# Attention scores of the latent layer from split operands, with the splits made one head pair ahead

## The chip, the cores and the metric

The program runs on one core of one Trainium2 chip as one launch. The metric is device time in microseconds (us). Every time of the profile below comes from one profiled execution; positions in it are us from the start of its span. Engines: TensorE (PE; PEld is its weight load), VectorE (DVE), ScalarE (ACT), GpSimd (POOL), and SyncE (SP), whose queue issues the DMAs of this stage.

## The reference

The program is a small transformer of several layers on 512 tokens of width 1024. Only the first mixer, latent attention with 16 heads, is touched:

```
def mla_mixer(h, pos, w_in, g_qa, w_qb, g_kva, w_kvb, g_q, g_k, w_o):
    proj = h @ w_in
    q_lat, kv_lat, k_rope = ...          # widths 384, 256, 32; k_rope is rotated by position
    q = (rms_norm(q_lat, g_qa) @ w_qb).reshape(B, S, 16, 96)
    kv = (rms_norm(kv_lat, g_kva) @ w_kvb).reshape(B, S, 16, 64 + 64)
    q = concatenate([q[..., :64], rope(q[..., 64:], pos)], axis=-1)
    k = concatenate([kv[..., :64], broadcast(k_rope, 16 heads)], axis=-1)
    v = kv[..., 64:]
    q, k = rms_norm(q, g_q), rms_norm(k, g_k)
    o = softmax(q @ k^T * 96 ** -0.5) @ v          # 16 heads, 512 x 512 scores each, fp32
    return o.reshape(B, S, 1024) @ w_o
```

Beside it, the layers' modulation (shift, scale and gate of every norm) is `silu(c) @ ada_w + ada_b`, with a matrix of 1024 x 6144 for each layer.

## The kernel before

**Pairs and steps.** Heads are worked off in 8 pairs. A pair has 4 steps (t = 0 to 3), one for each tile of 128 queries, so there are 32 steps, n = 0 to 31; n = 4p + t. Every engine has its own in-order program for the same loop over n, and the programs meet at semaphores only. Nothing reorders them: the order in the text is the order on the engine.

**What a step holds.** TensorE: the scores of step n (`scores`, L1365: a nope part qA, kA and a rope part qB, kB, for two heads, which lie on partitions 0 to 63 and 64 to 127), transposes of the probabilities of step n-1 (`turn`, L1377), a piece of the next pair's projections, and the product with the values of step n-1 (`values`, L1388). VectorE takes the maxima of the scores (`maxes`, L1708, L1711) and copies half of the transposes (L1715); ScalarE computes the exponentials (`exps`, L1549) and copies the other half (`turn_out`, L1555).

**The pair ahead.** During pair p, pair p+1 is prepared. At t=0 the keys' nope part is projected, at t=1 the sums of their squares, at t=2 the queries' rope part (`query_rope`), at t=3 the sums of the queries' squares (`query_sums`, L1351, on the sum of two squared parts that VectorE adds, `squares`, L1702), and the next but one pair's nope part (`query_nope`). Projections are in split precision: an fp32 operand is kept as a high part, rounded to the fast format fp32r, and a low part, the rest, and three products (high high, low high, high low; L1313 to L1315) are added. The head weights of pair p+2 are rounded by ScalarE at t=2 (`round_heads`, L1498), and GpSimd subtracts to get their low part (`rest`, L1787). The scores themselves are plain fp32 matmuls.

**The late modulation.** In the same stage two thirds of the first layer's modulation are summed: for each of 8 row blocks k of `ada_w`, two slots of 2048 columns (1 MB each) are loaded into h_free. Slot 0 is GpSimd's: four products with cond (L1796), then four additions (L1800). Slot 1 is VectorE's, in four parts (`late`, L1734): two at step n = 3k + 2 and two at n = 3k + 3, at the end of that step's work. At step 28, the first of the last pair, TensorE waits until both have done all 8 blocks (`late_used0`, `late_used1`) and then sums them (`ada_parts`, L682).

**What orders the loads.** SyncE's queue is in order too: `load(p)` (ten DMAs of head weights, waits for the low part of pair p-2), then `load_late(p-1, 1)`, then `load_late(p-1, 0)`, for p = 2 to 7, and both slots of block 7 last. The two lines that count here:

```
if k >= 1:
    sp.wait_ge(sg[f"late_used{s}"], sg.at(f"late_used{s}", k))
sp.dma_start(self.ada_slot(0, s, 2048), ...).then_inc(sg[f"late_in{s}"], 16)
```

So slot 0 of block k is asked for when GpSimd has finished block k-1, and slot 1 of block k+1 stands behind that wait in the queue. GpSimd's order is `rest(p)`, `late(p-1)` for p = 2 to 7, then `late(7)`.

Of the kernel before, what the change touches and what calls it, by code (L numbers as in the profile page):

```python
# [9 lines left out]
F32 = mybir.dt.float32  # L10
# [9 lines left out]
P = 128  # L20
# [125 lines left out]
class Kernel:  # L146
    def __init__(self, nc, ctx, ins, consts, out):
# [13 lines left out]
        self.h_free = nc.alloc_sbuf_tensor_at("h_free", [P, KT, SEQ], F32, offset=at_hi)  # L161
        self.ring = nc.alloc_sbuf_tensor_at("ring", [P, RING], F32, offset=at_ring)
# [1014 lines left out]
    def mla(self, block, g, layer, narrow):  # L1177
# [20 lines left out]
        sq_a, sq_b, spread = held[:, 4, :], held[:, 5, :], held[:, 6, :]  # L1198
        rk = self.rs[:]
# [71 lines left out]
        def _(pe):  # L1271
# [73 lines left out]
            def query_sums(p):  # L1345
                if p >= PAIRS:
                    return
                pe.wait_ge(sg["q_sq"], sg.at("q_sq", p + 1))
                pe.wait_ge(sg["qB_in"], sg.at("qB_in", p + 1))
                for t in range(TT):  # L1350
                    last = nc.tensor.matmul(self.ps[:, 1, 2 * t:2 * t + 2], sq_a[:, tile(t)], blk[:, 0:P:64], start=True, stop=True)  # L1351
                last.then_inc(sg["q_sums"], 1)

            def scores(n):
                p, t = divmod(n, TT)
                s = p % 2
                if t == 0:
                    pe.wait_ge(sg["qA_in"], sg.at("qA_in", p + 1))
                    pe.wait_ge(sg["qB_in"], sg.at("qB_in", p + 1))
                    pe.wait_ge(sg["kB"], sg.at("kB", p + 1))  # L1360
                if n >= 2:
                    pe.wait_ge(sg["probs"], sg.at("probs", 2 * n - 2))
                for x, (q, k) in enumerate(((qA, kA), (qB, kB))):
                    for h in range(2):
                        last = nc.tensor.matmul(self.ps[:, 2 + 2 * (n % 2) + h, :], q[rows(h), s, tile(t)], k[rows(h), s, :],  # L1365
                                                start=x == 0, stop=x == 1)
                        if x == 1:
                            last.then_inc(sg["scores"], 1)
# [94 lines left out]
        def _(act):  # L1463
# [47 lines left out]

            def key_squares(p):
# [15 lines left out]
            def rope_squares(p):  # L1528
# [3 lines left out]
                act.wait_ge(sg["q_sq"], sg.at("q_sq", p))  # L1532
# [36 lines left out]
            nope_squares(0)  # L1569
            v_out(4)  # L1570
# [3 lines left out]
            v_out(6)  # L1574
            rope_squares(0)
            v_out(7)
            query_roots(0)
            for n in range(STEPS + 1):
# [7 lines left out]
                if t == 0:  # L1586
                    key_squares(p + 1)
# [14 lines left out]
        def _(v):  # L1602
# [95 lines left out]
            def squares(p):  # L1698
                if p >= PAIRS:
                    return  # L1700
# [2727 lines left out]
```

## Time and profile before

| | us |
|---|---|
| median of 3 runs (lowest, highest) | 3328.61 (3326.34, 3331.56) |
| the profiled execution | 3330.1 |
| its span | 3327.8 |
| TensorE busy | 3171.1 (95%) |
| VectorE / ScalarE / GpSimd busy | 1915.7 / 1253.0 / 1289.4 |
| the 32 steps of attention | 162.6 to 375.8 |

The first scores of the pairs 0 to 7 start at 162.6, 187.5, 217.8, 243.1, 270.3, 297.5, 322.8 and 346.1 us. A pair takes 23 to 30 us, so the stage is 6% of the span. A row's duration is that of one instruction or of a merged run of like ones ("x8"); a matmul's duration includes its way through the array, so matmuls that follow each other overlap in the rows, and their cost on the engine is the distance of their starts. One fp32 matmul counts as two instructions in the profile.

### The profile page before, as it was taken

The page shows a single profiled execution, that of the slowest core. Times are in us where ns is not written, and L with a number is a line of the kernel's source. Part 1 is how long each engine was busy: PE and PEld are TensorE (multiplying, and loading weights), DVE is VectorE, ACT ScalarE, POOL GpSimd, SP SyncE. Part 2 cuts the span into 40 slices and gives each one's busy share as a digit, 9 for nine tenths or more (in the row PEclk, how much of TensorE's full clock was granted, in tenths as well). Part 3 has the DMA queues.
Part 4 walks back from the last instruction along what each step waited for, and adds up shares of the span by engine and source line. Part 5 has one row for each costly group of instructions (what it writes and reads, how often), then busy time and mean ns, then how long its engine had stood idle before and what let it go on. Part 6 is the DMA issues. An engine that isn't in the chain of part 4 may idle for free.

```text
span 3327.8 us, 61540 instructions
## 1 busy us (share of the span) xinstructions
PE 3171.1 (95%) x24750; PEld 2430.3 (73%) x24750; DVE 1915.7 (58%) x2441; ACT 1253.0 (38%) x2219; POOL 1289.4 (39%) x734
## 2 busy tenths in 40 slices
PE   7999899999999999999999998888899999999999
PEld 3455688887767767788887876666688888488887
DVE  6377475554454555656456685555466555854444
ACT  4355331224545555531233534333322224242223
POOL 0244344445655544344444432100245444044444
PEclk9999999999999999999999999898999999999999
DMA  8133145443434333245443221000155343023332
GB/s 315 53 96 112 60 165 172 164 169 109 118 90 118 106 92 107 72 143 188 147 175 114 80 72 46 10 14 20 34 198 198 129 163 105 19 89 95 98 98 89
DMA packets 284681, 369.17 MB, mean 111 GB/s; under 512 B 63368, under 2 KB 212396, under 8 KB 274220
## 3 DMA queue, kind: packets, MB, share of 16 engines
q1 hardware_dynamic: 280106, 355.22, 33.7%
q10 hardware_dynamic: 4354, 10.83, 0.8%
q8 instruction: 159, 2.61, 0.3%
q14 instruction: 62, 0.51, 0.0%
HBM read 353.39 MB, written 12.58 MB: 110 GB/s over the span
## 4 chain that ended last, share of the span: by engine, by line
PE 62%; issue 15%; DVE 9%; POOL 7%; DVEq 3%; ACT 2%; DMA 1%; POOLq 0%; ACTq 0%; SPq 0%
PE ps L567 10%; PE ps L568 10%; PE ps L571 10%; POOL w_lo L555 5%; PE ps L2108 2%; PE ps L2109 2%; PE ps L2110 2%; PE ps L2138 1%; PE ps L2140 1%; PE ps L2139 1%; PE ps L1277 1%; PE ps L2148 1%; PE ps L1365 1%; PE ps L3112 1%; PE ps L3114 1%
## 5 line engine op out<-in xcount | busy, mean ns | idle before, releaser
L555 POOL TENSOR_TENSOR w_lo<-w_raw,w_hi 128x1024 fp32r<-128x1024 f32 x288 | 715.6, 2485 | 981.2 <-ACT w_hi L546 981.2
L567 PE MATMUL ps<-h_hi,w_hi 128*128 128x512 f32 x2304 | 899.5, 390 | 9.7 <-DVE h_lo L977 3.7
L568 PE MATMUL ps<-h_hi,w_lo 128*128 128x512 f32 x2304 | 897.6, 390 | 0.0
L571 PE MATMUL ps<-h_lo,w_hi 128*128 128x512 f32 x2304 | 821.6, 390 | 0.0
L546 ACT ACTIVATE w_hi<-w_raw 128x1024 fp32r<-128x1024 f32 x288 | 305.5, 1061 | 1060.1 <-PE ps L571 1055.9
L567 PEld LDWEIGHTS ps<-h_hi,w_hi 128*128 128x128 f32 x2304 | 433.3, 188 | 104.2 <-issue 6.5
L571 PEld LDWEIGHTS ps<-h_lo,w_hi 128*128 128x128 f32 x2304 | 433.2, 188 | 90.4
L568 PEld LDWEIGHTS ps<-h_hi,w_lo 128*128 128x128 f32 x2304 | 433.4, 188 | 89.4
L2032 POOL TENSOR_TENSOR w_lo<-w_raw,w_hi 128x512 fp32r<-128x512 f32 x208 | 269.9, 1311 | 321.3 <-ACT w_hi L2301 317.9
L977 DVE TENSOR_TENSOR h_lo<-big,h_hi 128x512 fp32r<-128x512 f32 x100 | 243.5, 2435 | 227.6 <-ACT h_hi L546 227.5
L730 DVE SCALAR_TENSOR_TENSOR big<-yT,cond,big 128x2048 f32<-128x2048 f32 x63 | 179.2, 2845 | 87.2 <-DMA yT<-in_ada_w 86.8
L2301 ACT ACTIVATE w_hi<-w_raw 128x512 fp32r<-128x512 f32 x204 | 126.1, 627 | 184.2 <-PE ps L2110 98.7
L2108 PE MATMUL ps<-h_hi,w_hi 128*128 128x512 f32 x368 | 159.3, 433 | 7.3 <-DVE dil_h_lo L2438 6.6
L3063 POOL TENSOR_TENSOR w_lo<-w_raw,w_hi 128x512 fp32r<-128x512 f32 x70 | 95.8, 1372 | 152.9 <-ACT w_hi L2986 152.9
L2110 PE MATMUL ps<-dil_h_lo,w_hi 128*128 128x512 f32 x368 | 146.4, 398 | 0.0
L2109 PE MATMUL ps<-h_hi,w_lo 128*128 128x512 f32 x368 | 146.3, 398 | 0.0
L2712 DVE TENSOR_SCALAR tmp<-ps,cols 128x512 f32<-128x512 f32 x44 | 35.6, 810 | 140.6 <-PE ps L571 134.9
L3628 POOL TENSOR_TENSOR w_lo<-w_raw,w_hi 128x512 fp32r<-128x512 f32 x16 | 20.2, 1278 | 236.5 <-ACT w_hi L3999 236.5
L2340 ACT ACTIVATE tmp<-big 128x128 f32<-128x128 f32 (+1 forms) x192 | 81.9, 428 | 78.9 <-DVE big L2474 40.5
L3112 PE MATMUL ps<-h_hi,w_hi 128*128 128x512 f32 x248 | 99.9, 403 | 4.5 <-DVE big L3438 2.4
L3114 PE MATMUL ps<-h_lo,w_hi 128*128 128x512 f32 x248 | 97.3, 392 | 0.0
L3113 PE MATMUL ps<-h_hi,w_lo 128*128 128x512 f32 x248 | 97.3, 392 | 0.0
(556 smaller groups left out, 5246.6 us busy)
## 6 DMA issues: line engine op xcount, KB each, us to landing
w_raw<-in_mlp_w SPq DMA_DIRECT2D x128, 512.0 KB, 3.6
yT<-in_ada_w SPq DMA_DIRECT2D x56, 1024.0 KB, 5.9
w_raw<-in_dil_w_in SPq DMA_DIRECT2D x192, 256.0 KB, 3.1
w_raw<-in_ffn_w_up SPq DMA_DIRECT2D x176, 256.0 KB, 3.0
w_raw<-in_ffn_w_down SPq DMA_DIRECT2D x44, 512.0 KB, 3.6
h_free<-in_ada_w SPq DMA_DIRECT2D x18, 1024.0 KB, 5.0
w_raw<-in_ab_w_in SPq DMA_DIRECT2D x70, 256.0 KB, 2.9
yT<-in_ada_w SPq DMA_DIRECT2D x32, 512.0 KB, 6.1
```

The source lines that it names most:

```text
L546: return self.nc.scalar.activation(dst, src, ACT.Copy)
L555: self.nc.gpsimd.tensor_tensor(self.w_lo[:, s, :], self.w_raw[:, s, :], self.w_hi[:, s, :].bitcast(F32), ALU.subtract).then_inc(sg["w_spli ...
L567: self.nc.tensor.matmul(out, w_hi, h_hi, start=start, stop=False)
L568: self.nc.tensor.matmul(out, w_lo, h_hi, start=False, stop=False)
L571: return self.nc.tensor.matmul(out, self.w_hi[:, s, lo:lo + P], self.h_lo[:, h, :], start=False, stop=stop)
L730: last = self.nc.vector.scalar_tensor_tensor(dst, src, self.cond[:, b, k:k + 1], dst, ALU.mult, ALU.add)
L977: nc.vector.tensor_tensor(self.h_lo[:, j, :], rhs(n), self.h_hi[:, j, :].bitcast(F32), ALU.subtract)\
L2032: nc.gpsimd.tensor_tensor(quarter(self.w_lo, n), quarter(self.w_raw, n), quarter(self.w_hi, n).bitcast(F32), ALU.subtract).then_inc(sg["w_ ...
L2108: nc.tensor.matmul(self.ps[:, bank, :], w_hi, self.h_hi[:, k, :], start=k == 0, stop=False)
L2109: nc.tensor.matmul(self.ps[:, bank, :], w_lo, self.h_hi[:, k, :], start=False, stop=False)
L2110: last = nc.tensor.matmul(self.ps[:, bank, :], w_hi, h_lo[:, k, :], start=False, stop=k == KT - 1)
L3112: nc.tensor.matmul(self.ps[:, i % 2, :], w_hi, self.h_hi[:, k, :], start=k == 0, stop=False)
```

## The change

Each of the four operands of the scores (qA, kA, kB, qB, of both heads) gets a high part, copied with rounding by ScalarE (`high_part`), and a low part, subtracted by GpSimd (`low_part`), which lies over the operand itself. The high parts have two buffers, one in the ring, one in the large work buffer. A step's scores are then 12 fp32r matmuls for 4 fp32 matmuls (8 instructions). They wait for all four low parts of the pair. VectorE's addition of the squares goes; `query_sums` makes 8 matmuls of the two parts instead of 4 of their sum. GpSimd's late modulation is cut in two, products and additions, with the low parts and `rest` between them. SyncE's program is the same, row for row.

```
             def query_sums(p):
...
+                for t in range(TT):
+                    for x, part in enumerate((sq_a, sq_b)):
+                        last = nc.tensor.matmul(self.ps[:, 1, 2 * t:2 * t + 2], part[:, tile(t)], blk[:, 0:P:64],
+                                                start=x == 0, stop=x == 1)
...
             def scores(n):
                 if t == 0:
-                    pe.wait_ge(sg["qA_in"], sg.at("qA_in", p + 1))
-                    pe.wait_ge(sg["qB_in"], sg.at("qB_in", p + 1))
-                    pe.wait_ge(sg["kB"], sg.at("kB", p + 1))
+                    pe.wait_ge(sg["qk_lo"], sg.at("qk_lo", 4 * (p + 1)))
...
+                for x, (q, k, q_lo, k_lo) in enumerate(((QA, KA, qA_lo, kA_lo), (QB, KB, qB_lo, kB_lo))):
+                    q_hi, k_hi = high[s][:, q, :], high[s][:, k, :]
+                    for y, (a, b) in enumerate(((q_hi, k_hi), (q_lo[:, s, :], k_hi), (q_hi, k_lo[:, s, :]))):
+                        for h in range(2):
+                            last = nc.tensor.matmul(self.ps[:, 2 + 2 * (n % 2) + h, :], a[rows(h), tile(t)], b[rows(h), :],
+                                                    start=x == 0 and y == 0, stop=x == 1 and y == 2)
...
+            def high_part(p, kind, src, made):
+                act.wait_ge(sg[made], sg.at(made, p + 1))
+                nc.scalar.activation(high[p % 2][:, kind, :], src[:, p % 2, :], ACT.Copy).then_inc(sg["qk_hi"], 1)
...
                 if t == 0:
+                    high_part(p + 1, QA, qA, "qA_in")
...
                 elif t == 2:
+                    high_part(p + 1, KA, kA, "kA")
                     rope_squares(p + 1)
+                    high_part(p + 1, KB, kB, "kB")
                     round_heads(p + 2)
+                    high_part(p + 1, QB, qB, "qB_in")
...
-            def squares(p):
-                v.wait_ge(sg["qA_sq"], sg.at("qA_sq", p + 1))
-                nc.vector.tensor_tensor(sq_a, sq_a, sq_b, ALU.add).then_inc(sg["q_sq"], 1)
...
+            def late_products(k):
+                pool.wait_ge(sg["late_in0"], sg.at("late_in0", 16 * (k + 1)))
+                for c in parts:
+                    last = nc.gpsimd.tensor_tensor(total_late[:, c] if k == 0 else slot[:, c], slot[:, c], cond, ALU.mult)
+                if k == 0:
+                    last.then_inc(sg["late_used0"], 1)
...
+            def late_sums(k):
+                if k == 0:
+                    return
+                for c in parts:
+                    last = nc.gpsimd.tensor_tensor(total_late[:, c], slot[:, c], total_late[:, c], ALU.add)
+                last.then_inc(sg["late_used0"], 1)
+            def low_part(p, n, kind, src, lo):
+                pool.wait_ge(sg["qk_hi"], sg.at("qk_hi", 4 * p + n + 1))
+                nc.gpsimd.tensor_tensor(lo[:, s, :], src[:, s, :], high[s][:, kind, :].bitcast(F32), ALU.subtract)\
+                    .then_inc(sg["qk_lo"], 1)
...
-            late(0)
-            for p in range(2, PAIRS):
-                rest(p)
-                late(p - 1)
-            late(KT - 1)
+            for p in range(PAIRS):
+                late_products(p)
+                low_part(p + 1, 0, QA, qA, qA_lo)
+                low_part(p + 1, 1, KA, kA, kA_lo)
+                low_part(p + 1, 2, KB, kB, kB_lo)
+                rest(p + 2)
+                low_part(p + 1, 3, QB, qB, qB_lo)
+                late_sums(p)
```

GpSimd, one turn of its loop in the middle of the stage, before (L1787 is the head weights' low part, L1796 the late products, L1800 the late additions):

```order
L1787 TENSOR_TENSOR head_w_lo<-big,head_w_hi 128x512 [waits head_hi]
L1787 TENSOR_TENSOR head_w_lo<-big,head_w_hi 128x512
L1796 TENSOR_TENSOR h_free<-h_free,cond 128x512 [waits late_in0]
L1796 TENSOR_TENSOR h_free<-h_free,cond 128x512 x3
L1800 TENSOR_TENSOR ring<-h_free,ring 128x512 x4
```

And now (L1828 is a low part, L1801 the head weights' low part, L1811 the products, L1820 the additions; y_lo holds the queries' low parts):

```order
L1811 TENSOR_TENSOR h_free<-h_free,cond 128x512 [waits late_in0]
L1811 TENSOR_TENSOR h_free<-h_free,cond 128x512 x3
L1828 TENSOR_TENSOR y_lo<-yT,qk_hi_860 128x512 [waits qk_hi]
L1828 TENSOR_TENSOR kA_lo<-big,qk_hi_860 128x512 [waits qk_hi]
L1828 TENSOR_TENSOR kB_lo<-big,qk_hi_860 128x512 [waits qk_hi]
L1801 TENSOR_TENSOR head_w_lo<-big,head_w_hi 128x512 [waits head_hi]
L1801 TENSOR_TENSOR head_w_lo<-big,head_w_hi 128x512
L1828 TENSOR_TENSOR y_lo<-yT,qk_hi_860 128x512 [waits qk_hi]
L1820 TENSOR_TENSOR ring<-h_free,ring 128x512 x4
```

The additions, which free slot 0, have moved from right behind the products to behind the low part of the next pair's rope queries.

ScalarE, from the exponentials of step t=2 to those of t=3, before (L1533 is the rope queries' square, L1498 the rounding of head weights, L1555 `turn_out`):

```order
L1549 ACTIVATE tmp,big<-ps,big 128x512 [waits turned,maxes] x2
L1533 ACTIVATE yT<-ps 128x512 [waits q_sq,qB_full]
L1498 ACTIVATE head_w_hi<-big 128x1024 [waits qB_full,head_w1]
L1555 ACTIVATE tmp<-ps 128x512 [waits turned]
L1549 ACTIVATE tmp,big<-ps,big 128x512 [waits turned,maxes] x2
```

And now (L1524 is a high part, L1547 the square, L1506 the rounding, L1569 `turn_out`):

```order
L1563 ACTIVATE tmp,big<-ps,big 128x512 [waits turned,maxes] x2
L1524 ACTIVATE qk_hi_859<-big 128x512 [waits kA]
L1547 ACTIVATE yT<-ps 128x512 [waits q_sums,qB_full]
L1524 ACTIVATE qk_hi_859<-big 128x512 [waits kB]
L1506 ACTIVATE head_w_hi<-big 128x1024 [waits qB_full,head_w1]
L1524 ACTIVATE qk_hi_859<-yT 128x512 [waits qB_in]
L1569 ACTIVATE tmp<-ps 128x512 [waits turned]
```

Three high parts now stand ahead of `turn_out`, which had one square and one rounding ahead of it.

## Rows read from the trace of the kernel before

**Rows 1.** TensorE in order of time, pair 4: start us, us, line, operands, count.

```profile
270.28 1.99 PE L1365 MATMUL ps<-big,yT 64*128 64x512 f32 x8
...
288.24 1.99 PE L1365 MATMUL ps<-big,yT 64*128 64x512 f32 x8
...
290.15 0.66 PE L1377 MATMUL ps<-c_ident,tmp 128*128 128x128 f32 x4
...
292.69 1.05 PE L1351 MATMUL ps<-c_blk,yT 128*128 128x2 f32 x8 [1.89 <-DVE yT L1702]
...
293.61 0.48 PE L1313 MATMUL ps<-lat_hi,head_w_hi 128*128 128x512 f32 x1
...
293.92 0.39 PE L1314 MATMUL ps<-lat_hi,head_w_lo 128*128 128x512 f32 x1
...
297.46 1.99 PE L1365 MATMUL ps<-big,yT 64*128 64x512 f32 x8
```

**Rows 2.** Groups by shape, TensorE, 165 to 385 us: count, busy us, mean ns, idle before.

```profile
L1351 PE MATMUL ps<-c_blk,yT 128*128 128x2 f32 x56 | 7.1, 248 | 7.2 <-DVE yT L1702 7.2
```

**Rows 3.** TensorE in order of time, start of the program.

```profile
56.16 1.49 PE L294 MATMUL ps<-points,table 128*64 128x512 bf16 x12
```

**Rows 4.** ScalarE in order of time, pair 4, steps 2 and 3.

```profile
283.27 0.58 ACT L1555 ACTIVATE tmp<-ps 128x512 f32<-128x512 f32 x1
...
286.56 0.78 ACT L1549 ACTIVATE tmp<-ps,big 128x512 f32<-128x512 f32 x1 [0.62 <-DVE big L1711]
...
287.33 0.58 ACT L1533 ACTIVATE yT<-ps 128x512 f32<-128x512 f32 x1
...
287.81 1.05 ACT L1498 ACTIVATE head_w_hi<-big 128x1024 fp32r<-128x1024 f32 x1
...
288.76 0.59 ACT L1555 ACTIVATE tmp<-ps 128x512 f32<-128x512 f32 x1
```

**Rows 5.** Groups by shape, ScalarE, 165 to 385 us.

```profile
L546 ACT ACTIVATE h_hi<-hT 128x512 fp32r<-128x512 f32 x2 | 1.2, 619 | 0.0
```

**Rows 6.** Groups by shape, GpSimd, 155 to 385 us.

```profile
L1800 POOL TENSOR_TENSOR ring<-h_free,ring 128x512 f32<-128x512 f32 x28 | 38.6, 1412 | 1.0
...
L1787 POOL TENSOR_TENSOR head_w_lo<-big,head_w_hi 128x512 fp32r<-128x512 f32 x12 | 17.4, 1474 | 81.1 <-ACT head_w_hi L1498 81.1
```

**Rows 7.** SyncE's queue in order of time.

```profile
185.84 0.82 SPq L1246 DMA_DIRECT2D h_free<-in_ada_w  x2
...
275.58 2.68 SPq L1241 DMA_DIRECT2D big<-in_mla_w_qb  x4
...
281.46 0.49 SPq L1241 DMA_DIRECT2D big<-in_mla_w_kvb  x1
```

**Rows 8.** GpSimd in order of time.

```profile
193.32 4.04 POOL L1796 TENSOR_TENSOR h_free<-h_free,cond 128x512 f32<-128x512 f32 x4 [11.22 <-DMA h_free<-in_ada_w]
...
334.33 4.04 POOL L1796 TENSOR_TENSOR h_free<-h_free,cond 128x512 f32<-128x512 f32 x4 [5.09 <-DMA h_free<-in_ada_w]
```

**Rows 9.** VectorE in order of time, rows of pairs 4 and 5.

```profile
281.67 1.41 DVE L1734 SCALAR_TENSOR_TENSOR ring<-h_free,cond,ring 128x512 f32<-128x512 f32 x2
...
295.96 0.69 DVE L1668 COPY yT<-ps 128x512 f32<-128x512 f32 x1 [0.94 <-PE ps L1315]
...
301.94 1.41 DVE L1734 SCALAR_TENSOR_TENSOR ring<-h_free,cond,ring 128x512 f32<-128x512 f32 x2
...
319.82 2.94 DVE L1734 SCALAR_TENSOR_TENSOR ring<-h_free,cond,ring 128x512 f32<-128x512 f32 x2
```

**Rows 10.** TensorE in order of time, last pair.

```profile
346.10 1.99 PE L1365 MATMUL ps<-big,yT 64*128 64x512 f32 x8
...
350.29 1.07 PE L682 MATMUL ps<-ring,c_ones 128*32 128x512 f32 x8
...
365.84 1.12 PE L1377 MATMUL ps<-c_ident,tmp 128*128 128x128 f32 x4
```

**Rows 11.** Stretch: us, busy by engine, granted clock, DMA share, GB/s.

```profile
350.00:373.00 23.00, 18.91 (x148) 10.86 (x143) 8.50 (x20) 10.03 (x22) 0.00 (x0) 0.93 0.14 46
```

More of the change, by code:

```diff
@@ L1198, in mla @@
         sq_a, sq_b, spread = held[:, 4, :], held[:, 5, :], held[:, 6, :]
+        qA_lo, qB_lo = self.y_lo[:, 0:2, :], self.y_lo[:, 2:4, :]
+        kA_lo, kB_lo = split("kA_lo", 5376, [2, SEQ]), split("kB_lo", 6400, [2, SEQ])
+        high = [nc.alloc_sbuf_tensor_at("qk_hi_0", [P, 4, SEQ], F32R, offset=self.at_ring), split("qk_hi_1", 7936, [4, SEQ])]
+        QA, KA, KB, QB = range(4)
         rk = self.rs[:]
@@ L1347, in query_sums @@
                     return
-                pe.wait_ge(sg["q_sq"], sg.at("q_sq", p + 1))
+                pe.wait_ge(sg["qA_sq"], sg.at("qA_sq", p + 1))
+                pe.wait_ge(sg["qB_sq"], sg.at("qB_sq", p + 1))
                 pe.wait_ge(sg["qB_in"], sg.at("qB_in", p + 1))
                 for t in range(TT):
-                    last = nc.tensor.matmul(self.ps[:, 1, 2 * t:2 * t + 2], sq_a[:, tile(t)], blk[:, 0:P:64], start=True, stop=True)
+                    for x, part in enumerate((sq_a, sq_b)):
+                        last = nc.tensor.matmul(self.ps[:, 1, 2 * t:2 * t + 2], part[:, tile(t)], blk[:, 0:P:64],
+                                                start=x == 0, stop=x == 1)
                 last.then_inc(sg["q_sums"], 1)
@@ L1357, in scores @@
                 if t == 0:
-                    pe.wait_ge(sg["qA_in"], sg.at("qA_in", p + 1))
-                    pe.wait_ge(sg["qB_in"], sg.at("qB_in", p + 1))
-                    pe.wait_ge(sg["kB"], sg.at("kB", p + 1))
+                    pe.wait_ge(sg["qk_lo"], sg.at("qk_lo", 4 * (p + 1)))
                 if n >= 2:
                     pe.wait_ge(sg["probs"], sg.at("probs", 2 * n - 2))
[L1363 to L1368, printed above, removed]
+                for x, (q, k, q_lo, k_lo) in enumerate(((QA, KA, qA_lo, kA_lo), (QB, KB, qB_lo, kB_lo))):
[4 more added lines that the diff above has]
+                                                    start=x == 0 and y == 0, stop=x == 1 and y == 2)
+                            if x == 1 and y == 2:
+                                last.then_inc(sg["scores"], 1)
             def turn(n, h):
@@ L1569, in _ @@
             nope_squares(0)
+            high_part(0, QA, qA, "qA_in")
             v_out(4)
@@ L1574, in _ @@
             v_out(6)
+            high_part(0, KA, kA, "kA")
             rope_squares(0)
+            high_part(0, KB, kB, "kB")
             v_out(7)
+            high_part(0, QB, qB, "qB_in")
             query_roots(0)
@@ L1586, in _ @@
                 if t == 0:
+                    high_part(p + 1, QA, qA, "qA_in")
+                if t == 0:
                     key_squares(p + 1)
@@ L1746, in _ @@
             rope_in(0)
-            squares(0)
             for n in range(STEPS + 1):
@@ L1755, in _ @@
                     key_nope_in(p + 1)
-                elif t == 3:
-                    squares(p + 1)
                 if n < STEPS:
```

25 lines of the change are left out of this document (14 added, 11 removed).

## The prediction

> **What bounds the kernel now.** I read the busy shares first: TensorE is busy for 95% of the span, so time is won or lost where TensorE waits or works longer. Then TensorE in order of time through one pair of heads: in pair 4 its blocks follow each other without a hole, except for 1.89 us in front of the query sums [rows 1]. Over seven pairs this hole comes to 7.2 us, in four of them [rows 2]. So TensorE bounds the stage with small gaps, and ScalarE, GpSimd and the loads matter only where they come late. They are therefore read next, each against the moment at which it is wanted. I count from S, the start of a pair's first scores (270.28 in pair 4, 297.46 in pair 5).
>
> **The scores on TensorE.** A step's scores hold it for 1.91 us (288.24 to 290.15) [rows 1]. The new block has 12 single-pass matmuls. One alone costs 0.31 down to 0.23 us (the distance of starts, 293.61, 293.92, 294.15) [rows 1], so 12 in a row would take 2.76. But the two heads lie on different halves of the array. The nearest rows for single-pass matmuls that run side by side are the 12 of the program's start, also 512 columns, though halved by columns and in bf16: 12 took 1.49 us, the last one's way through the array included [rows 3]. Six slots of 0.23 make 1.38. The sums of squares load as many weights of 128 columns with almost nothing to stream, 0.13 each (8 in 1.05) [rows 1], which gives 1.57. I take 1.42, between the first two: 0.5 us less a step. The ends are 1.3 (the 1.49 without the last one's way) and 2.76.
> The Trainium skill ("TensorE: Matmul & The Clock Gate", LDWEIGHTS) says that a weight load takes time by its columns and not by its rows, columns / 1.2 ns. By it the half-height loads of the scores are no cheaper than full ones, 107 ns each, and 12 make 1.28 us: it speaks against any gain beyond that. The 0.13 us of the sums of squares agrees with it roughly; no row here has a half-height load that binds.
>
> **Query sums.** 8 more matmul instructions, 1.05 us more per pair. The wait for VectorE's addition goes: 7.2 us in all. What is late next is ScalarE.
>
> **ScalarE.** Each high part is a copy of 512 columns, 0.62 us [rows 5]. The one at t=0 has slack. Those of t=2 and t=3 stand ahead of `turn_out`, which TensorE's second group of transposes awaits. The two score blocks before t=2 bring 1.0 us. The third brings nothing by itself, since its transposes already started as `turn_out` ended (283.27 plus 0.58) [rows 4]. So the exponentials of t=2, before at S+16.3 (286.56), start at S+15.3 and end with their accumulator read at S+16.05. Then three high parts, the square (0.58), the rounding (1.05) and `turn_out` (0.59) follow [rows 4]: 1.86+2.22 = 4.1, end at S+20.15. TensorE has finished its scores at S+18.4 and waits 1.8 us. With 0.5 of transposes and 2.1 of query sums it is at the projection at S+22.7, and from there to the next S it needs 3.85 (293.61 to 297.46) [rows 1]: a pair of 26.6 us. Before it was 27.2 where the sums waited 1.9, and 25.3 where they did not (two of pairs 0 to 5). So -0.6 x 4 + 1.3 x 2 = +0.2; pair 6 has no rounding and comes out even; the last pair, with nothing to prepare, wins 4 x 0.5 = 2.0; the first scores come 1.0 later, by the longer query sums. Together -0.8 us. The PE saving of 16 us is thus nearly used up, and that is before the late modulation.
>
> **GpSimd and slot 0.** Four low parts and two halves of the head weights come per pair, 1.45 us each (1474 ns, to fp32r), four additions 1412 ns each [rows 6]. The keys' high part is there at S+16.65. Low part KA ends at 18.1, KB at 19.55, the head weights at 22.5, QB at 23.95. The next scores (26.6) don't wait for it. But the late additions now come behind it, end at S+29.6, 3.0 us into the next pair, and only then is slot 0 free. Before, they followed the products at once.
>
> **What stands behind that wait on SyncE.** Slot 0 of block k-1, then ten loads of head weights, which take 6.4 us to issue (275.58 to 281.95) [rows 7], then slot 1 of block k, which lands 5.1 us later (GpSimd waited 5.09 for such a load with nothing beside it; with both slots in flight 6.7, issued by 186.66, used at 193.32) [rows 7, 8]. So slot 1 of block k lands 3.0+6.4+5.2 = 14.6 us into pair k-1. VectorE wants it at step 3k+2:
> - Blocks up to 4: at t=2 or later, S+18 for block 4: in time.
> - Block 5, t=1 of pair 4: before at S+11.4 (281.67) [rows 9], less 1.0: 10.4. VectorE stands still 4.2 us.
> - Block 6, t=0 of pair 5: before at S+4.5 (301.94) [rows 9], less 0.5: 4.0. It stands 10.6.
> - Block 7, t=3 of pair 5, before at S+22.4 (319.82) [rows 9]. No head weights are left to load; both slots are issued 3.0 us into pair 6 and land at 9.7. VectorE then has its two parts (1.2 each beside a busy GpSimd) and a copy (0.69) [rows 9] before the maxima, at 12.8 and not 1.5: 11.3 us.
> VectorE is in order; behind the waiting multiply-add stand the maxima and its half of the transposes, and behind those ScalarE and TensorE. Each is a delay of the whole stage.
> - Block 8, GpSimd's last: pair 6 has no head weights to subtract and takes 23.3, so its additions end at 26.7, S7+3.3. The load takes 5.1, the products 4.0 [rows 8], the additions 5.7 plus issue: 18.2. TensorE wants it at step 28, before 4.2 after S (346.10, 350.29) [rows 10], now 3.7: 14.5 us more.
> Sum 4.2+10.6+11.3+14.5 = 40.6 us. Bounds: each landing may be 1 us earlier or 2 later, and VectorE had some idle time in these steps: 33 to 48.
>
> **The clock.** After its idle time in the last pair TensorE ran at 1.2 GHz for a while: four transposes took 1.12 where they take 0.66 [rows 1, 10], and the granted clock of that stretch was 0.93 [rows 11]. Four new waits of 4 to 14 us let me expect more such stretches. The transposes lost 0.46 there, and the whole stretch of 23 us, at 0.93 of the clock, 1.6. Three times that is 5 us, my value; the ends are 0 and 14.
> The Trainium skill ("TensorE: Matmul & The Clock Gate", HAM oscillation) says that groups of matmuls with waits between them fall back to the slow clock each time. Its rule and this row agree, and by it every one of the four waits would cost.
>
> **Sum.** -0.8 + 40.6 + 5 = +44.8 on the profiled execution's 3330.1 (its span 3327.8 and 2.3 around it): 3374.9. The median is 1.5 below that execution: 3373. VectorE loses 7 additions and gains nothing; where GpSimd runs beside it its multiply-adds go from 1.41 to 2.94 for two [rows 9], which I count inside the bounds.
>
> **Rivals.**
> - B, the halves don't run side by side: every matmul 0.23, 0.85 us more a step. For it: no row has a single-pass matmul of 64 rows. Against: the fp32 scores do run in pairs (eight instructions of 589 ns and more within 1.99) [rows 1]. 32 x 0.85 less what ScalarE's lateness hides, some 23 us on top of mine: 3396.
> - C, VectorE is not held, only the end is: if slot 1 comes early enough for blocks 5 to 7. It would need the additions to end some 11 us sooner. 14.5 + 2 - 0.8: 3345.
> - D, no load is late, since the additions slip in before the low parts' waits: 3328, no change. Against it stands the order on GpSimd.
> - E, faster: also `turn_out` is in time, so TensorE keeps its 32 x 0.5, 16, and the 7.2 of waits, less 8.4 of longer sums, 15 in all: 3314. The point from which it decides: if ScalarE's copies end by S+18.4 and slot 0 is free by the end of its pair's t=0. The first needs copies of 0.2 us.
>
> **Chances.** Mine 0.77, B 0.08, C 0.05, D 0.05, E 0.05. Faster by over 0.2% (6.7 us, about what three runs can tell from no change) 0.05; within 0.2% 0.05; slower 0.90. The range: mine from 33 - 8 (scores at 1.3, ScalarE less late, no half clock) to 48 + 14 + 2, 3354 to 3393; stretched by a part of C and B: 3348 to 3395.
>
> **What would show it.** The changed kernel's waits name the loads of `ada_w` into h_free as what VectorE's multiply-adds wait for, three times, some 4, 11 and 13 us or more; TensorE waits at the first `ada_parts` of the last pair for GpSimd's additions, over 10 us; pairs 0 to 3 take 25.5 to 27 us; the block of 12 matmuls takes 1.3 to 1.6 us; at t=3 TensorE waits for `turn_out`. The half clock shows behind the long waits. I am wrong if pairs 4 and 5 are no longer than pair 3, or if the last pair has no such wait; then slot 0 was freed earlier than I read. If the block takes over 2 us, it is B.

## The result, and the profile after

The changed kernel takes 3369.94 us (median of 4 runs, 3368.66 to 3370.7), the kernel before 3327.48 (median of 4, 3321.85 to 3331.56): a ratio of 1.0131 with a 95% interval of 1.0116 to 1.0146, 42 us more. The forecast was 3373, its range 3348 to 3395. The profiled execution took 3368.66 us, its span is 3366.8, 39.0 more than before.

The stage's own numbers, from TensorE's rows in order of time:

| us | before | after |
|---|---|---|
| first scores of pair 0 | 162.61 | 162.05 |
| pairs 0 to 6, each | 24.85, 30.32, 25.30, 27.20, 27.18, 25.32, 23.32 | 24.57, 29.59, 27.70, 28.36, 30.49, 37.30, 34.58 |
| first scores of the last pair | 346.10 | 374.64 |
| last product with the values | 374.67 | 414.80 |

The last row gives 40.1 us, all of the difference. The first view of after is its table of waits, 160 to 420 us: who waited, for what, us in total, how often, the longest.

```profile
POOL h_free L1811 <- DMA h_free<-in_ada_w: 38.1, 7, 8.2
...
DVE ring L1751 <- DMA h_free<-in_ada_w: 27.9, 3, 14.6
...
PE ps L683 <- POOL ring L1820: 10.9, 1, 10.9
...
PE ps L1385 <- ACT tmp L1569: 9.4, 14, 1.2
...
PE ps L1408 <- DVE big L1736: 9.3, 2, 8.7
...
PE ps L1396 <- DVE tmp L1732: 8.9, 2, 8.2
...
PE ps L1318 <- DVE big L1706: 3.1, 1, 3.1
```

The second row is VectorE at its late modulation (`late`, now L1751), held by the loads of slot 1; no such row exists in the table of before. The third is TensorE at the first `ada_parts` of the last pair. Together 38.8 us in four waits. GpSimd's 38.1 costs nothing by itself. The fourth row is `turn_out` (L1569), late in 14 steps. The last three are what VectorE's waits became on TensorE, which lacks its results for the spread, the values and the projections. The wait of [rows 2] at the query sums is gone.

VectorE in order of time shows the three waits; each row is start, duration, what ran, and in brackets the idle time ahead of it:

```profile
286.92 1.42 DVE L1751 SCALAR_TENSOR_TENSOR ring<-h_free,cond,ring 128x512 f32<-128x512 f32 x2 [3.83 <-DMA h_free<-in_ada_w]
...
316.50 1.41 DVE L1751 SCALAR_TENSOR_TENSOR ring<-h_free,cond,ring 128x512 f32<-128x512 f32 x2 [9.52 <-DMA h_free<-in_ada_w]
...
349.27 1.48 DVE L1751 SCALAR_TENSOR_TENSOR ring<-h_free,cond,ring 128x512 f32<-128x512 f32 x2 [14.56 <-DMA h_free<-in_ada_w]
```

They stand in pair 4, in pair 5, and across the end of pair 5 (blocks 5, 6 and 7 of slot 1); the rows that answer to them in [rows 9] have no bracket. The cause is read on GpSimd and on SyncE. GpSimd, pair 4 and the last pair:

```profile
266.83 1.28 POOL L1828 TENSOR_TENSOR y_lo<-yT,qk_hi 128x512 fp32r<-128x512 f32 x1
268.07 5.90 POOL L1820 TENSOR_TENSOR ring<-h_free,ring 128x512 f32<-128x512 f32 x4
278.98 4.03 POOL L1811 TENSOR_TENSOR h_free<-h_free,cond 128x512 f32<-128x512 f32 x4 [5.01 <-DMA h_free<-in_ada_w]
...
298.70 1.29 POOL L1828 TENSOR_TENSOR y_lo<-yT,qk_hi 128x512 fp32r<-128x512 f32 x1
299.94 5.00 POOL L1820 TENSOR_TENSOR ring<-h_free,ring 128x512 f32<-128x512 f32 x4
...
371.07 4.95 POOL L1820 TENSOR_TENSOR ring<-h_free,ring 128x512 f32<-128x512 f32 x4
380.85 4.03 POOL L1811 TENSOR_TENSOR h_free<-h_free,cond 128x512 f32<-128x512 f32 x4 [4.82 <-DMA h_free<-in_ada_w]
385.02 4.92 POOL L1820 TENSOR_TENSOR ring<-h_free,ring 128x512 f32<-128x512 f32 x4
```

Slot 0 is multiplied at 278.98 to 283, but its additions (L1820) stand behind the low parts of the next pair, the last of which ends at 300.0. They end at 304.9. Right behind the products they would have ended near 288, so slot 0 is free some 17 us later than it could be. SyncE's queue in order of time:

```profile
281.68 23.62 SPq L1251 DMA_DIRECT2D h_free<-in_ada_w  x2
305.35 2.03 SPq L1246 DMA_DIRECT2D big<-in_mla_w_qb  x4
...
311.06 0.49 SPq L1246 DMA_DIRECT2D big<-in_mla_w_kvb  x1
311.60 0.47 SPq L1251 DMA_DIRECT2D h_free<-in_ada_w  x1
```

The first row holds slot 1 of block 5 and, at its end, slot 0 of block 5, asked for when the additions of block 4 ended. Behind it come the ten loads of head weights, 6.2 us, and only at 311.60 slot 1 of block 6, which VectorE then gets at 316.50.

TensorE in order of time, the end of pair 3, which has no long wait:

```profile
261.19 0.50 PE L1373 MATMUL ps<-qk_hi 64*128 64x512 f32 x2
261.53 0.40 PE L1373 MATMUL ps<-qk_hi,y_lo 64*128 64x512 f32 x2
261.76 0.39 PE L1373 MATMUL ps<-kA_lo,qk_hi 64*128 64x512 f32 x2
...
264.02 0.63 PE L1385 MATMUL ps<-c_ident,tmp 128*128 128x128 f32 x4 [1.18 <-ACT tmp L1569]
264.49 1.85 PE L1358 MATMUL ps<-c_blk,yT 128*128 128x2 f32 x16
267.01 0.77 PE L1318 MATMUL ps<-lat_hi,head_w_hi 128*128 128x512 f32 x1 [0.68 <-POOL head_w_lo L1801]
267.58 0.63 PE L1319 MATMUL ps<-lat_hi,head_w_lo 128*128 128x512 f32 x1
...
270.11 0.40 PE L1319 MATMUL ps<-lat_hi,head_w_lo 128*128 128x512 f32 x1
```

Two things are to be seen. The scores' matmuls come in pairs, two in 0.23 us, so the halves of the array do run side by side; a step's block lasts 1.59 us (243.91 to 245.50 in this trace) against 1.91 of [rows 1]. And behind the 1.18 us of waiting and the query sums the projection's matmuls start 0.43 us apart (267.58, 268.00) and not 0.23 as in [rows 1]: the engine is at 1.2 GHz until about 270. The clock over the whole stage says the same. A row is a stretch, the busy time of each engine, the granted clock, DMA share and GB/s; before:

```profile
160.00:400.00 240.00, 219.92 (x1502) 141.82 (x1502) 156.85 (x257) 113.95 (x237) 98.35 (x73) 0.98 0.29 86
```

And after:

```profile
160.00:400.00 240.00, 195.79 (x1487) 143.91 (x1487) 127.38 (x230) 114.62 (x243) 123.03 (x101) 0.89 0.25 73
```

240 us at 0.98 and 0.89 are 4.8 and 26.4 us of full-speed TensorE time that were not granted. I call 240 x (1 - clock) the ungranted time below; part of it fell into waits and cost nothing. The clock has two digits, which is 1.2 us of this time. The stretch also holds what lies behind a version's last values (1.7 us of ungranted time in before and in e1, 3.4 in e5), and it misses 1.7 us at the end of the stage of after; these three figures are from the clock in stretches of 2 us.

### The profile page after: what moved, and what is told of

Its sections match the earlier page's. It is cut to its first block, busy times and chain, and to the rows that moved or that the text cites. A ratio compares the mean times of both kernels' runs of the same rounds, so it can differ in the third digit from the quotient of the medians.

```text
span 3366.8 us, 61972 instructions
## 1 busy us (share of the span) xinstructions
PE 3179.5 (94%) x24942; PEld 2456.4 (73%) x24942; DVE 1904.0 (57%) x2433; ACT 1268.3 (38%) x2251; POOL 1323.6 (39%) x766
## 4 chain that ended last, share of the span: by engine, by line
PE 61%; issue 14%; DVE 9%; POOL 8%; DVEq 3%; ACT 3%; DMA 2%; SPq 0%; ACTq 0%; POOLq 0%
PE ps L568 10%; PE ps L572 10%; PE ps L569 10%; POOL w_lo L556 5%; PE ps L2143 2%; PE ps L2145 2%; PE ps L2144 2%; PE ps L1282 1%; PE ps L2173 1%; PE ps L2175 1%; PE ps L2174 1%; PE ps L2183 1%; PE ps L3147 1%; PE ps L3149 1%; DVE big L3406 1%
## 5 line engine op out<-in xcount | busy, mean ns | idle before, releaser
L568 PE MATMUL ps<-h_hi,w_hi 128*128 128x512 f32 x2304 | 900.4, 391 | 10.2 <-DVE h_lo L978 3.7
```

The lines of the kernel that those rows point to most:

```text
L568: self.nc.tensor.matmul(out, w_hi, h_hi, start=start, stop=False)
```

## The experiments

Each is timed against the kernel before on the same chip, and ratios are compared, not medians. 0.1% is 3.3 us. "Last values" is the start of the stage's last product with the values in the profiled execution; before it is 374.67. What follows it is the same work in every version, yet took between 2945 and 2963 us in these executions (the span less the last values; before 2953), so that last values, of one execution each, and ratios, of four and more, can part by some us.

| version | ratio (95%) | last values | wait for `turn_out` | ungranted |
|---|---|---|---|---|
| after | 1.0131 (1.0116 to 1.0146) | 414.80 | 9.4 | 26.4 |
| e1, additions first | 1.0037 (1.0024 to 1.0049) | 388.45 | 11.1 | 21.6 |
| e2, slot 1 from ScalarE's queue | 1.0081 (1.0063 to 1.0099) | 400.33 | 11.3 | 21.6 |
| e3, e1 with the high part of QB behind `turn_out` | 1.0035 (1.0021 to 1.0050) | 391.94 | 7.4 | 24.0 |
| e4, before with the query sums alone | 0.9974 (0.9964 to 0.9984) | 368.44 | 0.8 | 2.4 |
| e5, e1 with two copies behind `turn_out` | 1.0010 (0.9997 to 1.0023) | 384.31 | 4.0 | 19.2 |
| e6, e1 with `query_nope` first | 1.0098 (1.0070 to 1.0126) | 403.22 | 10.9 | 21.6 |
| e7, e5 with `query_nope` first | 1.0045 (1.0031 to 1.0060) | 393.48 | 3.7 | 14.4 |
| e8, e1 with fp32 scores | 1.0017 (1.0002 to 1.0032) | 385.86 | 6.1 | 9.6 |
| e9, e10 with VectorE's addition | 1.0007 (0.9994 to 1.0020) | 377.41 | 3.9 | 14.4 |
| e10, e5 with the head weights first | 0.9993 (0.9980 to 1.0006) | 373.53 | 4.0 | 9.6 |
| e11, e10 with the last block earlier | 0.9977 (0.9966 to 0.9987) | 367.20 | 4.0 | 4.8 |
| e12, e11 with fp32 scores | 0.9981 (0.9969 to 0.9993) | 370.73 | 0.8 | 2.4 |

**e1: the additions go back behind the products.** In GpSimd's loop:

```
                 late_products(p)
+                late_sums(p)
                 low_part(p + 1, 0, QA, qA, qA_lo)
...
-                late_sums(p)
```

> The changed kernel with GpSimd's late additions right behind its products again, ahead of the low parts. My theory (slot 0 is freed too late, everything else of the loss follows): VectorE's three waits for the loads (3.8, 9.5 and 14.6 us) and the half clock behind them go, the wait at the first ada_parts falls from 10.9 to some 3.5 us (the last products now stand behind the last low part), and the time is 3330, 3325 to 3336. Rival (the low parts load GpSimd, or ScalarE's copies delay the stage, whatever the order of the additions): 3345 or more. Rival (the change as such gains once the order is mended): below 3320.

VectorE's waits for the loads are gone and the one at `ada_parts` is 1.1 us, where I expected some 3.5. The order of four additions is therefore worth 0.94% of the 1.31%, 31 us by the ratios and 26 by the last values. But the version should have been level with before and is 0.37% slower. Its trace shows where, TensorE at the end of pair 3:

```profile
269.13 0.63 PE L1385 MATMUL ps<-c_ident,tmp 128*128 128x128 f32 x4 [1.15 <-ACT tmp L1569]
269.59 1.84 PE L1358 MATMUL ps<-c_blk,yT 128*128 128x2 f32 x16
272.12 0.77 PE L1318 MATMUL ps<-lat_hi,head_w_hi 128*128 128x512 f32 x1 [0.68 <-POOL head_w_lo L1801]
272.69 0.63 PE L1319 MATMUL ps<-lat_hi,head_w_lo 128*128 128x512 f32 x1
...
276.23 1.98 PE L1396 MATMUL ps<-tmp,big 128*64 128x128 f32 x16
```

The projection runs at 1.2 GHz throughout and the values behind it take 1.98 instead of 1.09 us. The clock falls in this way at the end of each of the pairs 0 to 6. A pair takes 24.7 to 30.9 us, most over 27.4.

**e2: the order stays, slot 1 is asked for by ScalarE's queue.** Then only the end should suffer:

```
-                for s in (1, 0):
-                    load_late(p - 1, s)
+                load_late(p - 1, 0)
...
+                if n >= 4 and n % 3 == 1 and n // 3 < KT:
+                    k = n // 3
+                    act.wait_ge(sg["late_used1"], sg.at("late_used1", k))
+                    act.dma_start(self.ada_slot(0, 1, 2048), ...).then_inc(sg["late_in1"], 16)
```

> The changed kernel with the loads of slot 1 (VectorE's) issued from ScalarE's queue at step 3k+1 and no longer from SyncE's, so that they stand behind no wait for slot 0. GpSimd's order stays. My theory: only VectorE's waits go, 27.9 us and some 3 to 5 of half clock with them; the wait for GpSimd's additions at step 28 stays, 10 to 15 us: 3338, 3334 to 3343. Rival (the loads themselves are slow, or GpSimd's low parts hold VectorE through the shared memory port): less than 10 us gained, 3360 or more.

Its table of waits, 160 to 420 us:

```profile
PE ps L1383 <- ACT tmp L1567: 11.3, 16, 1.3
PE ps L683 <- POOL ring L1822: 11.1, 1, 11.1
```

VectorE's wait is down to 1.0 us, and the end's stays at 11.1. So the coupling through SyncE's queue is what held VectorE. The gain is 0.5%, 17 us, not the 32 I wrote: the version has in full the slower pairs of e1, which the waits of after had partly covered. Between e1 and e2 lie 10.0 us more of the wait at `ada_parts` and 11.9 us at the last values (0.44% by the ratios): the wait in the last pair costs its full length.

**e3: less in front of `turn_out`.** On ScalarE `high_part(p + 1, QB, ...)` moves from t=2 to behind `turn_out` at t=3.

> As e1, and the high part of the rope queries is made behind turn_out at the start of t=3 and no longer ahead of it. My theory: ScalarE's queue in front of turn_out holds TensorE 1.2 us at t=3 of seven pairs in the changed kernel; 0.62 of it goes seven times, 4 us less than e1: 3326. Rival (TensorE is not bound there, the wait is hidden by what follows): within 1 us of e1.

A miss, though the rival's number (within 1 us of e1) was met: the wait for `turn_out` falls from 11.1 to 7.4 us, but GpSimd gets the copy later, its head weights wait behind it, and TensorE waits 4.6 us for them instead of 1.4. Nothing is won.

**e4: before, with nothing but the query sums changed.** 16 matmuls for 8, and no addition on VectorE:

```
-                    last = nc.tensor.matmul(..., sq_a[:, tile(t)], blk[:, 0:P:64], start=True, stop=True)
+                    for x, part in enumerate((sq_a, sq_b)):
+                        last = nc.tensor.matmul(..., part[:, tile(t)], blk[:, 0:P:64], start=x == 0, stop=x == 1)
...
-                    squares(p + 1)
```

> The kernel before with only the query squares added in TensorE's accumulator (8 more small matmul instructions a pair, no addition on VectorE), scores in fp32, no high or low parts. My theory: 8 x 1.05 us more on TensorE against 7.2 us of waits gone: within 2 us of before, 3326 to 3331. Rival (VectorE's freed time, 1.3 us a pair, shortens the chain scores, maxima, exponentials): 5 to 8 us less.

This part of the change alone makes the kernel 0.26% faster, 9 us. My theory missed; the rival's number, 5 to 8 us, is the nearer. TensorE, pair 4, the place of the wait in [rows 1]:

```profile
286.12 1.84 PE L1353 MATMUL ps<-c_blk,yT 128*128 128x2 f32 x16
287.83 0.47 PE L1313 MATMUL ps<-lat_hi,head_w_hi 128*128 128x512 f32 x1
```

No wait, no half clock, here and in every other pair of this version. The 7.2 us of waits are bought with 0.8 us of longer sums a pair, 5.6 in seven, which would leave 1.6; but the first scores of pair 7 come 5.2 us sooner after those of pair 0 (178.25 against 183.49). Pairs 1, 3 and 4 are 3.9, 1.3 and 1.3 us shorter, pairs 2 and 5 0.8 and 0.6 longer. Part of it is the clock: from 200 to 240 us it was granted at 0.96 before and at 1.00 here, 1.6 us. That the absence of seven additions on VectorE brings the rest is likely, but no run separates it.

**e5: two copies behind `turn_out`.** From e1: KB and QB at t=3 behind `turn_out`, KA behind the square, and on GpSimd `rest` ahead of the low part of KB.

> As e1, with ScalarE's order at the end of a pair: square, high part KA, rounding; then at t=3 turn_out, and only then the high parts KB and QB (GpSimd's head weights go ahead of low part KB). In e1 TensorE waits 1.15 us for turn_out at t=3, makes 4 transposes and 16 two-column matmuls, and then runs 3.4 us at the half clock, in every pair. Theory 1 (the loss of e1 is ScalarE's lateness and the half clock that follows a stretch with little streamed): the wait goes, most of the half-clock stretches go, pairs take 25 us in place of 28, and the time is 15 to 25 us below e1. Theory 2 (the 16 two-column matmuls alone bring the half clock): 5 to 8 us below e1, the half clock stays in most pairs.

It came out near the second theory, 0.27% (9 us) below e1: the wait for `turn_out` is 4.0 us and the half clock remains in the pairs 0 to 5. (The profiled execution was 7 us above this version's median, but 6 of them lie behind the last values. By these the version is 9.6 us slower than before, by the ratio 3; why is open.) TensorE, pair 3:

```profile
264.54 0.63 PE L1385 MATMUL ps<-c_ident,tmp 128*128 128x128 f32 x4
265.00 1.84 PE L1358 MATMUL ps<-c_blk,yT 128*128 128x2 f32 x16
267.84 0.47 PE L1318 MATMUL ps<-lat_hi,head_w_hi 128*128 128x512 f32 x1 [1.00 <-POOL head_w_lo L1802]
268.15 0.50 PE L1319 MATMUL ps<-lat_hi,head_w_lo 128*128 128x512 f32 x1
268.44 0.63 PE L1320 MATMUL ps<-lat_lo,head_w_hi 128*128 128x512 f32 x1
```

Here the fall of the clock follows one wait of 1.00 us behind the query sums. Pairs 1 and 4 have such a wait too (0.97 and 0.98), pair 0 one of 0.46. In pairs 2 and 5 the clock falls with a gap of only 0.2 us behind the sums, too short for the profile to name a wait.

**e6 and e7: the dense block ahead of the sparse one.** In e1 and in e5 `query_nope(p + 2)` goes ahead of `query_sums(p + 1)`.

> As e1, with TensorE's two pieces of work at t=3 exchanged: the nine wide matmuls of the next but one pair's queries come first, then the 16 two-column matmuls of the query sums. The work and ScalarE's late turn_out are the same. Theory 1 (the half clock comes from the wait, the transposes and the sums standing in one piece): the stretches at the half clock are gone or rare, and the time is 7 to 12 us below e1. Rival (the clock falls by the sum of waits and sparse work in the pair, wherever it stands): same as e1 within 3 us.

> As e5 and with e6's exchange. If ScalarE's lateness and the place of the sums are two ways to one thing, the half clock, it is within 3 us of the better of e5 and e6; if each has a cost of its own, it is 4 us or more below the better one. Against before I expect 3315 to 3325 where before is 3330: faster than both kernels.

Both missed: they are not faster than e1 and e5 but 0.6% and 0.35% slower. The projection was moved up by 1.8 us, while its weights' low part, in GpSimd's order, came no earlier: TensorE waited for `head_w_lo` 11.9 us (6 times, up to 2.4) in e6 and 13.7 (up to 2.7) in e7. They say nothing of the order of sparse and dense, only that the head weights had no slack.

**e8: e1 with plain fp32 scores, all copies and subtractions kept.** The scores are products of the low parts alone, without the high parts.

```
-                    for y, (a, b) in enumerate(((q_hi, k_hi), (q_lo[:, s, :], k_hi), (q_hi, k_lo[:, s, :]))):
+                for x, (q, k) in enumerate(((qA_lo, kA_lo), (qB_lo, kB_lo))):
...
+                        last = nc.tensor.matmul(..., q[rows(h), s, tile(t)].bitcast(F32), k[rows(h), s, :].bitcast(F32), ...)
```

> As e1, with the scores as four fp32 matmuls (8 instructions) a step on the low parts alone (the high parts are left out of the product); all copies, subtractions and waits stay. Theory 1 (the split block is shorter, 0.5 us a step, and worth having; the half clock comes from ScalarE's wait and the sparse sums): 5 to 15 us above e1, with half-clock stretches as in e1. Theory 2 (the split scores stream half the columns, and with them in the pair the clock falls behind the sparse sums, as it doesn't in the kernel with the sums alone): the half-clock stretches are gone or rare, pairs take 27 us, and the time is that of e1 or up to 8 us below it.

The score block is 0.32 us longer a step, 10 us in all, and the kernel is 0.2% (7 us) faster than e1. The stage's row, to be read against 0.91 in e1:

```profile
160.00:400.00 240.00, 218.62 (x1521) 142.32 (x1521) 144.26 (x248) 125.73 (x263) 133.75 (x105) 0.96 0.27 82
```

Ungranted time falls from 21.6 to 9.6 us, and the wait for `turn_out` from 11.1 to 6.1. The second theory had the time right, and half of the rest: before the last pair the clock falls in pairs 1, 3 and 4, where a second wait (0.66, 0.47 and 0.66 us, for `head_w_lo`) stands behind the sums, and not in pairs 0, 2 and 5, where TensorE waits 0.8 us for `turn_out` alone. In e1 it falls in these too. That the split scores "stream half the columns" is not what the rows show: 12 matmul instructions of 512 columns in 1.59 us stand for 8 of 512 in 1.91. In e1 the shorter scores gave their gain back: 5 us by ScalarE's lateness, and by what is left over the rest through the clock. One rival is not tested: e8 also gives TensorE other numbers to multiply, the small low parts alone.

**e9 and e10: the head weights first.** On ScalarE the rounding goes ahead of the high part of KA, on GpSimd `rest` ahead of the low part of KA. e9 also gives the squares' addition back to VectorE.

```
                 low_part(p + 1, 0, QA, qA, qA_lo)
-                low_part(p + 1, 1, KA, kA, kA_lo)
                 rest(p + 2)
+                low_part(p + 1, 1, KA, kA, kA_lo)
```

> As e5, with the head weights ahead of high and low part KA on ScalarE and GpSimd, and the addition of the squares back on VectorE, right behind its rope queries at t=2, so that TensorE makes 8 two-column matmuls a pair and not 16. Theory (the clock falls behind the 16 sparse matmuls): half-clock stretches in few pairs, pairs of 25 us, 8 to 15 us below e10. Rival (the addition is in TensorE's way as it was before): within 3 us of e10.

> As e5, with the head weights ahead of high and low part KA on ScalarE and GpSimd. In e5 TensorE waits 1.0 us for their low part at t=3 of pairs; the wait goes, some 4 us less than e5; the half-clock stretches stay, since the 16 two-column matmuls stay. If they go too, the waits at t=3 and not the sparse matmuls brought them, and it is 10 us or more less.

e10 is 0.17% (6 us) below e5 and level with before. TensorE, pair 3, the same place as in e5:

```profile
260.22 0.63 PE L1385 MATMUL ps<-c_ident,tmp 128*128 128x128 f32 x4
260.68 1.84 PE L1358 MATMUL ps<-c_blk,yT 128*128 128x2 f32 x16
262.47 0.47 PE L1318 MATMUL ps<-lat_hi,head_w_hi 128*128 128x512 f32 x1
262.77 0.40 PE L1319 MATMUL ps<-lat_hi,head_w_lo 128*128 128x512 f32 x1
```

The 1.00 us of waiting behind the sums is gone, and with it the half clock in the pairs 1, 3, 4 and 5: pairs 3 to 5 take 25.5, 25.2 and 25.3 us, in e5 27.8, 27.8 and 26.9. But it still falls in pairs 0 and 2 of e10, which have no wait for the weights either. TensorE, pair 0:

```profile
180.04 1.84 PE L1358 MATMUL ps<-c_blk,yT 128*128 128x2 f32 x16
181.74 0.52 PE L1318 MATMUL ps<-lat_hi,head_w_hi 128*128 128x512 f32 x1
182.06 0.63 PE L1319 MATMUL ps<-lat_hi,head_w_lo 128*128 128x512 f32 x1
```

The next start is 0.43 us later (182.49), the spacing of 1.2 GHz, until 185. So pairs 3 and 4 win 2.2 and 2.6 us, of which 1.0 is the wait itself, and pair 5, which had the half clock in e5 behind a gap of 0.2 us, 1.5. One microsecond of waiting at this place cost about two where the clock fell with it. That the waits bring most of the falls is read from six pairs against two, in one trace each; that they alone do is refuted by pairs 0 and 2. The gain, 6 us by the ratios and 10.8 at the last values, lies between my two outcomes (4, or 10 and more), and the intervals of the two ratios overlap. e9's theory, 8 to 15 us below e10, missed: it lies 0.14% above e10, within the intervals of the two; its trace has a wait of 5.3 us for the head weights again, so the addition on VectorE has no gain to show.

**e11: the last late block ahead of the last pair's keys.** e10 still waited 3.7 us at `ada_parts`:

```profile
347.93 1.94 PE L683 MATMUL ps<-ring,c_ones 128*32 128x512 f32 x8 [3.74 <-POOL ring L1821]
349.79 1.98 PE L1396 MATMUL ps<-tmp,big 128*64 128x128 f32 x16
351.70 1.12 PE L1385 MATMUL ps<-c_ident,tmp 128*128 128x128 f32 x4
```

```
+                if p == PAIRS - 2:
+                    late_products(p + 1)
                 low_part(p + 1, 1, KA, kA, kA_lo)
...
+            late_sums(PAIRS - 1)
```

> The version with the head weights first, and in it the products of the last late block moved ahead of the key parts of pair 7, its additions behind all low parts. The last pair's wait at the first ada_parts was 3.7 us there and its stretch from the first scores to the last values 33.3 us (340.26 to 373.53), against 28.6 before (346.10 to 374.67). Theory: the wait and the half clock behind it (eight matmuls 1.94 us, the values 1.98, the transposes 1.12) are all of the 4.7 us, so the wait goes below 1.5 us, the stretch to 28 to 29 us, and the time falls by 4 to 5 us: ratio to before 0.997 to 0.9985. Rival: the low parts of pair 7 are now late, the last pair starts 2 us or more later, and nothing is won: ratio 0.999 or more.

As the theory had it, and a little more. The same three rows of e11:

```profile
345.34 1.06 PE L683 MATMUL ps<-ring,c_ones 128*32 128x512 f32 x8 [0.97 <-POOL ring L1821]
346.33 1.09 PE L1396 MATMUL ps<-tmp,big 128*64 128x128 f32 x16
347.36 0.66 PE L1385 MATMUL ps<-c_ident,tmp 128*128 128x128 f32 x4
```

2.8 us less waiting, and 0.9, 0.9 and 0.5 us less for the same work at full clock. The last pair, from its first scores to the last values, takes 26.8 us, in e10 33.3. The version has everything the change adds and is 0.23% faster than before and 1.5% faster than after. Its pairs 0 to 6 are those of e10, with the falls of the clock in pairs 0 and 2.

**e12: e11 with plain fp32 scores.**

> The version with the last block moved, but its scores are fp32 matmuls of the low parts alone (four instead of twelve single-pass ones; the high parts are left out of the product, so that the scores are not those of the reference). It costs the same copies and subtractions. Theory: where no wait is left, the split scores keep what they save, 0.32 us a step, 32 times, 10 us: this version is 8 to 12 us slower than the one with the last block moved, ratio about 1.0005 to 1.002. Rival, what the pair of versions with the additions first showed: the split scores bring the half clock and lose it again, so that this version is as fast or faster, with less half clock in the stage.

The scores are again products of the low parts alone. The theory's 8 to 12 us did not come: the last values come 3.5 us later than in e11, and the times (0.9981 against 0.9977) can't be told apart. Of the rival the clock came true: before the last pair it does not fall in e12. Where all waits are short, 12 split matmuls win 10 us of TensorE time over 4 fp32 ones; 3.2 of it goes to the wait for `turn_out` (4.0 against 0.8) and up to 2.4 to the clock. And e11 is no faster than e4, which splits nothing. So both e4 and e11 beat the two kernels; the split adds nothing that these runs can measure.

## Why the prediction was right

The place and the mechanism were right: slot 0 is freed late, what stands behind it in SyncE's queue comes late, and VectorE and then the last pair wait for it. The sum was right too, +44.8 us forecast against 42 measured, but that it came so near is luck: two of its terms were mis-sized in opposite directions.

- **The waits for slot 0 and what stands behind it.** Forecast 4.2, 10.6, 11.3 and 14.5 us, measured 3.83, 9.52, 14.56 and 10.87: 40.6 against 38.8. The third is no like for like: of the 14.56, 5.35 lie ahead of the first scores of pair 6 (340.06), where VectorE had slack. The slot landed 9.2 us behind them (forecast 9.7), the maxima followed at 11.2 (12.8). The fourth was mis-sized because pair 6 grew from 23.3 to 34.6 us: block 6's additions ended 1.4 us into the last pair and not 3.3, those of the eighth and last block (number 7; the prediction's "block 8") at 15.3 and not 18.2. e1 and e2 show both ways of the coupling.
- **What these waits are worth.** Here a step was off: "each is a delay of the whole stage". The waits on VectorE were 27.9 us, but TensorE, in the three last rows of the table, waited 21.3 for it, and 3.1 of that kind it had had before (1.4, 0.6 and 1.1). With the 10.9 of the end that is 29 us more, and taking the cause away (e1) gave 26 us at the last values and 31 by the ratios. While VectorE stood still, TensorE went on with what was ready, and ScalarE and GpSimd got ahead: pair 5 of after, 37.30 us, less its wait of 9.52 and the 5.35, is 22.4; in e1 the same pair takes 27.7.
- **The scores.** "I take 1.42": measured 1.59, a gain of 0.32 a step and 10 us in all, not 16. Six slots of 0.23 is right, so B falls; 0.2 us more goes to the first matmuls, whose starts are 0.34 apart, and to the change to the transposes. By the Trainium skill's loads of 107 ns ("TensorE: Matmul & The Clock Gate", LDWEIGHTS) twelve take 1.28, an estimate of the least, and 1.59 is above it. In e4 sixteen loads with almost nothing to stream take 1.71 us (286.12 to 287.83), 0.107 each, as the page has it. What sets the spacing of a pair, 0.23 us, these rows don't tell: it is that of one full-height matmul in [rows 1], and two loads of 0.107 come to 0.21.
- **ScalarE.** `turn_out` was 1.2 us late at t=3, forecast 1.8. In e1, where little else waits, it is 11.1 us in 16 times. The pairs without a long wait, 0 to 3, took 24.6, 29.6, 27.7 and 28.4 us where I named 25.5 to 27: the first is shorter, the others longer. The query sums cost 0.8 us more a pair and not 1.05.
- **"Together -0.8 us" and the clock, 5.** Both were undersized. e1 has neither long wait and is 12 us (by the ratio) to 14 us (by the last values) slower than before. Its terms: scores -10.2, sums +6.4 (8 times 0.8), the old wait -7.2, `turn_out` +10.3, `ada_parts` +1.1, together +0.4; the sum leaves 12 to 13. Ungranted time is 15 to 17 us more than before, and no other term of that size shows in the trace; that the rest is the clock is argued from this, since no run changes the clock alone. I expected the half clock behind long waits alone; it came in every pair of e1, around query sums with waits of 0.6 to 1.3 us beside them, and in two pairs of e5 behind 0.2 us, and in two of e10 behind none. The Trainium skill ("TensorE: Matmul & The Clock Gate", HAM oscillation) describes the fall behind waits of 3 to 5 us between blocks of matmuls. The trace of after agrees for its four long waits (3.1 to 10.9 us on TensorE, each with 1.2 GHz behind it); the falls in e1 come behind far shorter ones than that section names.
- **The sum.** Forecast 40.6 + 4.2; measured, by e1 and the ratios, 31 + 12 (each good to 5 or 6 us by the intervals). The waits were overrated by 10 us and the rest underrated by 8, and the two errors met.
- **Rivals.** C and D fell with the waits in the table. E's 15 us were out of reach; e11, where its two conditions nearly hold, wins 8. Its gains are not those of the split, as e12 and e4 show.

## What to carry to other kernels

Work that is added to an engine off the critical path delays what frees its buffers: follow each free-signal into the DMA queue that waits for it, and on to whatever stands behind it in that queue; here four additions moved behind the low parts cost 31 us on two other engines. Waits on different engines don't add up, so undo the largest and read the rest again before the sum is believed. And before an operation on the critical engine is made shorter, look at what will then be late: a microsecond of waiting beside sparse matmuls cost about two where the clock fell with it, and in e1 the shorter scores gave all of their 10 us back.

## What was not expected of the hardware

- **The clock fell around short waits beside sparse matmuls, and at times without one.** Sixteen matmuls of two columns in a row, 1.84 us, left the clock at full in all pairs of e4, which waits nowhere beside them. With 0.97 to 1.00 us of waiting behind them it fell to 1.2 GHz in all three pairs that have it (e5: 1, 3 and 4). Behind a gap of 0.2 us it fell in two more (e5: 2 and 5), and behind none in pairs 0 and 2 of e10, but not in its pairs 1, 3, 4 and 5. What decides it is open. In the kernel before, 1.89 us of waiting ahead of eight of them was not followed by a fall in pair 4 [rows 1], and 2.05 us at the same place of pair 1 was (the clock at 0.87, 0.50 and 0.78 in the 2 us stretches from 212 to 218).
- **What the engine does elsewhere counts too, it seems.** e1 and e8 have nearly the same waits at t=3 (in pair 3 1.15 and 0.84 us, then 0.68 and 0.47), but the ungranted time is 21.6 with split scores and 9.6 with fp32 scores; e11 and e12 differ likewise, 4.8 and 2.4. Why is open: e8 also spends 10 us more in its scores, so its waits are shorter, and it multiplies other numbers, and these runs don't part the three.
- **Two fp32r matmuls of 64 rows on the two halves of the array take 0.23 us together for 512 columns**, as one of 128 rows does.
- **GpSimd's subtractions to fp32r** took from 1.26 to 1.75 us in the trace of after. Both ends occur beside VectorE's multiply-adds of the late modulation: 1.28 at 266.83, where two of these lasted 3.53 us, and 1.75 at 294.10, where two lasted 2.48 (1.42 at 286.92, with GpSimd idle). Additions took 1.23 to 1.48 each.
